# A two-layer hybrid decoder step: norms, recurrent unit, token shift, RWKV pairs and memory attention put in another order, with chunk transition matrices made ahead of the chunk loop

## The chip, the cores and the metric

The kernel runs on one core of one Trainium2 chip. Its time is the device time of one execution in microseconds (us). The core has five engines that run side by side and meet only at semaphores: TensorE (PE, matmuls, with PEld for its weight loads), VectorE (DVE), ScalarE (ACT), GpSimd (POOL) and SyncE (SP, which only issues DMAs). TensorE's clock is throttled: the profile gives the granted share of full speed, 1.00 for 2.4 GHz and 0.50 for 1.2 GHz.

## What is computed

One inference step of a two-layer decoder on a prompt of 1024 tokens and 8 single-token samples, width 1024. Layer 0 mixes with an RWKV-7 recurrence (8 heads of 64) beside an RG-LRU (width 512), layer 1 with stick-breaking attention. Each layer then adds a cross attention over 256 memory tokens (4 heads of 128) and a SwiGLU. Every sub-layer starts with an RMS norm. Cut to what the change touches:

```python
def rms_norm(x, g): return x * rsqrt(mean(x * x) + eps) * g

def rwkv_lru_mixer(h, ...):
    p_rw, p_x, p_gate = split(h @ w_in)
    xs = p_rw + mu * (prev_row(p_rw) - p_rw)             # token shift
    r, k, v, dw, da, dg = split(xs)
    log_w = -exp(-softplus(-(w0 + tanh(dw) @ w2)) - 0.5); a = sigmoid(a0 + da @ a2)
    kk = normalise_per_head(k * k_k); k = k * (1 + (a - 1) * k_a)
    def step(S, r, w, k, v, kk, a):                      # one token, one head, S is 64 x 64
        S = S * w + (S @ -kk) (x) (kk * a) + v (x) k
        return S, S @ r
    y = head_norm(scan(step)) * lnx_w + lnx_b + bonus;  out_rw = y * g
    log_a = -8 * gate_r * softplus(-lam);  a_t = exp(log_a)      # RG-LRU
    b_t = sqrt(-expm1(2 * log_a)) * (gate_i * xc)
    hs = scan(h = a_t * h + b_t);  out_lru = hs * gelu(p_gate)

def memory_xattn(h, k, v):
    q = rms_norm(h @ wq, qn);  return softmax(q @ k.T / sqrt(128)) @ v
```

## The kernel before

Features lie on the 128 partitions and tokens along the free axis; the 1024 prompt tokens and the 8 samples make rows of 1032. Every stage is a `phase`: each engine has its own instruction list, in the order in which the code writes it, and `wait_ge` on a semaphore is the only tie. An instruction that waits holds up all that stand behind it on its engine.

**Norms** (`norm_scalar`, `norm_tensor`, `norm_vector`, `norm_pool`; called by `project` six times, once ahead of each input projection of a layer's three parts). ScalarE squares the 8 rows into two alternating buffers, TensorE sums them over the partitions, then ScalarE rounds two weight tiles (`between()`, L397 or L612 in the profile), takes the root (L286, which needs a table load), VectorE inverts it (L324), TensorE spreads it (L303), and VectorE scales the 8 rows (L330). ScalarE rounds each to its high part (L289), and the low part is a subtraction (L311): even rows on VectorE, odd rows on GpSimd. Weights and rows are split into a high and a low part since matmuls take rounded operands.

**The recurrent unit** (`rg_lru`). For four feature tiles VectorE forms the argument of the root from tanh t as 2t/(1+t), with an add (L1036), a reciprocal (L1037) and a product (L1038).

**Token shift** (`token_shift`). VectorE walks over 14 rows, a difference of neighbouring tokens (L1123) and a multiply-add (L1124) each. GpSimd meanwhile fills the triangular masks for the pairs with 67 small instructions (L1138 to L1176).

**RWKV pairs** (`rwkv_pair`, a loop of four iterations, two heads each, with a barrier between iterations). The 1024 tokens are cut into 16 chunks of 64. A front makes the decays and the scaled R, K, V, A and kk. TensorE transposes four of them and forms five products of 64x64 blocks (`gram`), which VectorE masks. The inverse of a unit triangular 64x64 block is built in 5 levels (L1505, L1513, L1517; the products of a level are masked on GpSimd, L1273, taken by ScalarE, L1411, and added on VectorE, L1346 and L1347). Then G, mak·v and inv·prod are formed (L1527, L1536), `sample_step` advances the 8 samples (VectorE with five spreads on TensorE, L1545), and the chunk loop runs. In it one chunk is: TensorE's G·S (L1559), VectorE adds to give u (L1358), TensorE b·u (L1573), VectorE makes the next state S (L1362), with the y products and k·v (L1568 to L1570, L1576) between them. A tail norms y per head, adds the bonus and gates.

**Memory attention** (`memory_middle`, twice). After the keys and values are made, 16 units (4 heads by 4 groups of 256 queries) run: `scores` on TensorE (L1907), maximum on VectorE (L1825), two exponentials on ScalarE (L1760), normalising on VectorE (L1831), `turn` on TensorE (transposes, L1918), a copy on ScalarE (L1777), `values` on TensorE (L1929). The scores have two banks. The samples' scores (`score_sample`, L1818 and L1819, with `spread_sample`, L1896) stand behind units 0 to 7 on VectorE.

## Time and profile before

| | |
|---|---|
| median of three runs | 4378.31 us (4375.2 to 4384.27) |
| the profiled execution | 4379.75 us, its span 4378.1 us, mean granted clock 0.905 |
| TensorE busy | 3683.7 us, 84% of the span |
| VectorE, ScalarE, GpSimd busy | 1796.9, 1059.9, 1084.5 us |

| stage | stretch, us | length | TensorE busy | VectorE busy | GpSimd busy | clock |
|---|---|---|---|---|---|---|
| norm and projection, layer 0 | 28.6 to 309.9 | 281.3 | 264.8 | 17.1 | 62.2 | 0.97 |
| recurrent unit | 320.4 to 414.4 | 94.0 | 17.6 | 87.0 | 1.0 | 0.63 |
| token shift | 417.8 to 464.2 | 46.4 | 0 | 35.4 | 42.0 | 0.50 |
| RWKV pairs, four iterations | 466.2 to 1061.4 | 595.2 | 411.3 | 306.7 | 64.5 | 0.74 |
| memory attention, layer 0 | 1247.7 to 1376.5 | 128.8 | 99.5 | 66.2 | 9.5 | 0.96 |
| feed-forward, layer 0 | 1550.4 to 2326 | 775.6 | 757.8 | 563.8 | 564.9 | 0.98 |
| memory attention, layer 1 | 3382 to 3511 | 129.0 | 100.7 | 66.2 | 9.8 | 0.95 |
| feed-forward, layer 1 | 3572 to 4359 | 787.0 | 766.5 | 151.8 | 168.1 | 0.98 |

A stage ends when its last engine ends, so the busy time of a stage has to be set against its length, stage by stage. Line numbers (L1358) are those of the kernel before; where a helper writes many stages, the tile names tell which. Names of buffers that are reused are those of their owner: `pair_e_prev` in a matmul is the masked product that lies in that space.

### The profile page before, as it was taken

The page shows a single profiled execution, that of the slowest core. Times are in us where ns is not written, and L with a number is a line of the kernel's source. Part 1 is how long each engine was busy: PE and PEld are TensorE (multiplying, and loading weights), DVE is VectorE, ACT ScalarE, POOL GpSimd, SP SyncE. Part 2 cuts the span into 40 slices and gives each one's busy share as a digit, 9 for nine tenths or more (in the row PEclk, how much of TensorE's full clock was granted, in tenths as well). Part 3 has the DMA queues.
Part 4 walks back from the last instruction along what each step waited for, and adds up shares of the span by engine and source line. Part 5 has one row for each costly group of instructions (what it writes and reads, how often), then busy time and mean ns, then how long its engine had stood idle before and what let it go on. Part 6 is the DMA issues. An engine that isn't in the chain of part 4 may idle for free. (4 is left out here: it accounts for less than half of the span.)

```text
span 4378.1 us, 64120 instructions
## 1 busy us (share of the span) xinstructions
PE 3683.7 (84%) x26728; PEld 3057.3 (70%) x26728; DVE 1796.9 (41%) x2024; ACT 1059.9 (24%) x1562; POOL 1084.5 (25%) x580
## 2 busy tenths in 40 slices
PE   7981567767887789999998997888887779999998
PEld 6980446656756358888886995444476469999998
DVE  2009544554224057677773004666721531111112
ACT  3112121222223031111112113555523331111111
POOL 2111301110211047877773210000011022122221
PEclk8996767767999789999998998999998989999999
DMA  3110000001220947777762124777722111111111
GB/s 115 49 28 5 4 7 7 5 4 66 83 87 20 334 162 244 242 251 246 247 229 79 44 61 178 268 298 291 273 78 99 56 35 48 49 48 44 49 45 63
DMA packets 323639, 496.65 MB, mean 113 GB/s; under 512 B 24206, under 2 KB 219035, under 8 KB 322840
## 3 DMA queue, kind: packets, MB, share of 16 engines
q1 hardware_dynamic: 208256, 423.22, 27.3%
q10 hardware_dynamic: 115096, 69.29, 5.3%
q8 instruction: 219, 3.59, 0.3%
q14 instruction: 68, 0.56, 0.0%
HBM read 465.80 MB, written 26.68 MB: 112 GB/s over the span
## 5 line engine op out<-in xcount | busy, mean ns | idle before, releaser
L567 POOL TENSOR_TENSOR w_lo<-w_raw,w_hi 128x1024 fp32r<-128x1024 f32 (+1 forms) x136 | 317.2, 2333 | 900.0 <-ACT w_hi L612 900.0
L419 POOL TENSOR_TENSOR w_lo<-w_raw,w_hi 128x1024 fp32r<-128x1024 f32 (+1 forms) x78 | 168.3, 2162 | 1343.0 <-ACT w_hi L397 1343.0
L718 PE MATMUL ps<-h_ffn_hi,w_hi 128*128 128x344 f32 (+1 forms) x1760 | 444.8, 350 | 10.9 <-DVE h_ffn_lo L311 7.0
L718 PE MATMUL ps<-h_ffn_lo,w_hi 128*128 128x344 f32 (+1 forms) x1760 | 442.4, 349 | 0.0
L718 PE MATMUL ps<-h_ffn_hi,w_lo 128*128 128x344 f32 (+1 forms) x1760 | 441.1, 348 | 0.0
L612 ACT ACTIVATE w_hi<-w_raw 128x1024 fp32r<-128x1024 f32 (+1 forms) x136 | 140.8, 1036 | 1207.4 <-PE ps L718 1204.2
L606 POOL TENSOR_TENSOR k_ring<-k_ring,query_rows 128x1024 f32<-128x1024 f32 x160 | 399.6, 2522 | 2.1 <-DMA k_ring<-in_cache_sb_k 2.1
L656 DVE TENSOR_REDUCE cache_logits<-k_ring 128x16 f32<-128x1024 f32 x256 | 307.7, 1220 | 136.0 <-POOL k_ring L606 132.8
L718 PEld LDWEIGHTS ps<-h_ffn_hi,w_hi 128*128 128x128 f32 x1760 | 310.1, 189 | 47.9 <-issue 10.3
L718 PEld LDWEIGHTS ps<-h_ffn_lo,w_hi 128*128 128x128 f32 x1760 | 312.3, 189 | 27.8
L718 PEld LDWEIGHTS ps<-h_ffn_hi,w_lo 128*128 128x128 f32 x1760 | 309.1, 188 | 27.8
L718 PE MATMUL ps<-hidden_hi,w_hi 128*128 128x344 f32 (+1 forms) x880 | 222.0, 350 | 6.4 <-DVE hidden_lo L670 6.4
L718 PE MATMUL ps<-hidden_lo,w_hi 128*128 128x344 f32 (+1 forms) x880 | 221.7, 349 | 0.0
L718 PE MATMUL ps<-hidden_hi,w_lo 128*128 128x344 f32 (+1 forms) x880 | 221.5, 349 | 0.0
L676 DVE TENSOR_TENSOR residual<-ps,residual 128x1024 f32<-128x1024 f32 (+1 forms) x96 | 116.9, 1226 | 241.6 <-PE ps L718 241.6
L668 DVE TENSOR_TENSOR hidden_pair<-ps,hidden_pair 128x1024 f32<-128x1024 f32 (+1 forms) x44 | 54.0, 1227 | 373.7 <-PE ps L718 373.7
L718 PEld LDWEIGHTS ps<-hidden_hi,w_hi 128*128 128x128 f32 x880 | 155.4, 189 | 22.4 <-DVE hidden_lo L670 7.1
L2253 DVE TENSOR_TENSOR_SCAN unbroken<-unbroken,ones 128x128 f32<-128x128 f32 (+7 forms) x128 | 166.4, 1342 | 0.0
L718 PEld LDWEIGHTS ps<-hidden_lo,w_hi 128*128 128x128 f32 x880 | 155.8, 189 | 14.0
L718 PEld LDWEIGHTS ps<-hidden_hi,w_lo 128*128 128x128 f32 x880 | 155.4, 189 | 14.0
L2424 PE MATMUL ps<-v_ring,cache_weights 128*32 128x512 f32 x1024 | 150.2, 658 | 1.9 <-ACT cache_weights L2356 1.9
L2394 PEld LDWEIGHTS ps<-ident,beta 128*128 128x128 f32 x576 | 65.7, 148 | 103.9 <-issue 75.0
(497 smaller groups left out, 6849.0 us busy)
## 6 DMA issues: line engine op xcount, KB each, us to landing
k_ring<-in_cache_sb_k SPq DMA_DIRECT2D x256, 512.0 KB, 4.5
v_ring<-in_cache_sb_v SPq DMA_DIRECT2D x256, 512.0 KB, 6.3
w_raw<-in_w_ffn_gate ACTq DMA_DIRECT2D x44, 512.0 KB, 4.0
w_raw<-in_w_ffn_up ACTq DMA_DIRECT2D x44, 512.0 KB, 3.9
w_raw<-in_w_ffn_down ACTq DMA_DIRECT2D x40, 512.0 KB, 3.5
w_raw<-in_w_in_ab SPq DMA_DIRECT2D x22, 512.0 KB, 3.8
ahead_w<-in_w_ffn_gate SPq DMA_DIRECT2D x5, 2048.0 KB, 20.2
ahead_w<-in_w_ffn_up SPq DMA_DIRECT2D x5, 2048.0 KB, 19.9
```

The lines of the kernel that those rows point to most:

```text
L419: pool.tensor_tensor(W[m % 2].lo[:, :, :], raw[m % 2][:, :, :], W[m % 2].hi[:, :, :].bitcast(F32), ALU.subtract).then_inc(s.w_low, 1)
L567: eng.tensor_tensor(block_of(W[j % 2].lo, j), block_of(raw[j % 2], j), block_of(W[j % 2].hi, j).bitcast(F32), ALU.subtract).then_inc(s.w_l ...
L606: pool.tensor_tensor(kring[:, m % KR, :], kring[:, m % KR, :], qrows[:, m // PAGES % 2, :], ALU.mult).then_inc(s.pool_prod, 1)
L612: act.activation(block_of(W[j % 2].hi, j), block_of(raw[j % 2], j), ACT.Copy).then_inc(s.w_high, 1)
L656: dve.tensor_reduce(Z[:, b % 2, PAGES - 1 - p:512:PAGES], kring[:, m % KR, :].rearrange("p (h c) -> p h c", c=HD), AX.X, ALU.add).then_inc ...
L668: dve.tensor_tensor(split(whole), out_of(FIRST_PRODUCT[j]), split(gate), ALU.mult).then_inc(s.hid_raw, 1)
L676: dve.tensor_tensor(x, out_of(q), x, ALU.add).then_inc(s.added, 1)
L718: last = pe.matmul(ps[:, (q % slots) * nb + n, 0:w], wp, xp[:, n * w:(n + 1) * w], start=k == 0 and a == 0, stop=k == kt - 1 and a == 2)
L2253: dve.tensor_tensor_scan(back, back, g.ones[:, 0:1].to_broadcast([P, W]), 1.0, ALU.mult, ALU.mult).then_inc(s.scanned[h], 1)
L2394: last = pe.transpose(ps[:, t_bank(key), k * P:(k + 1) * P], beta[:, n % 2, h, 512 * c + k * P:512 * c + (k + 1) * P], g.ident[:, :])
L2424: last = pe.matmul(ps[32 * j:32 * j + 32, PV, :], at, vring[:, (m + o) % VR, half * 512:(half + 1) * 512], start=n == 0, stop=n == PAGES / ...
```

## The change

- **Norms.** Even rows are squared on ScalarE, odd rows on VectorE, into one buffer each. The root stands ahead of the two weight roundings. Every low part is split by columns, 640 on VectorE and 392 on GpSimd.
- **Recurrent unit.** With a the decay already at hand, 1 - a² = (1 + a²)·tanh, so the root's argument takes a square and one multiply-add, no reciprocal. The 67 mask instructions of GpSimd move here.
- **Token shift.** Nine of the fourteen differences (`POOL_ROWS`) are GpSimd's.
- **RWKV pairs.** In the front ScalarE's order changes (the square of kk first, the root ahead of the exponentials), GpSimd scales K and R, and the transposes come as V, K, A, kk in four banks. Only the first two of the five gram products are masked before the inverse begins; products 2 and 3 are issued ahead of level 1, product 4 inside it. After the levels one more product, G in token order (`gt_tok`), and from it per chunk a transition matrix `step` = I + G·b and an addend `added` = decay·(k·v + b·hh). `sample_step` follows. The chunk loop keeps all 16 states: a chunk is one product and one VectorE instruction. u is formed for eight chunks at once (after chunk 8 and after the loop), the y products follow it. The tail has one VectorE instruction fewer.
- **Memory attention.** The samples' scores are all taken ahead of the 16 units, while the value rows are made. The scores have a third bank, TensorE runs two units ahead, and `values` comes before `turn`.

The core of the diff:

```diff
-    for k in range(DT):
-        if k >= 2:
+    for k in range(0, DT, 2):
+        if k:
             act.wait_ge(s.summed, k - 1)
-        act.activation(room.sq[:, k % 2, :], g.X[:, k, 0:N], ACT.Square).then_inc(s.squared, 1)
-    between()
+        act.activation(room.sq[:, 0, :], g.X[:, k, 0:N], ACT.Square).then_inc(s.squared, 1)
     act.wait_ge(s.summed, DT)
     act.activation(room.rms[:, :], ps[0:32 * n, 6, 0:w], ACT.Sqrt, scale=1.0 / D, bias=g.epsc[0:32 * n, 0:1]).then_inc(s.rooted, 1)
+    between()
...
-def normed_low(eng, s, room, H, k):
+def normed_low(eng, s, room, H, k, cols, done):
     eng.wait_ge(s.high, k + 1)
-    eng.tensor_tensor(H.lo[:, k, :], room.sq[:, k % 2, :], H.hi[:, k, :].bitcast(F32),
-                      ALU.subtract).then_inc(s.low_pool if k % 2 else s.low_dve, 1)
+    eng.tensor_tensor(H.lo[:, k, cols], room.sq[:, k % 2, cols], H.hi[:, k, cols].bitcast(F32), ALU.subtract).then_inc(done, 1)
+LOW_DVE, LOW_POOL = slice(0, 640), slice(640, None)
...
+    for k in range(1, DT, 2):
+        if k >= 3:
+            dve.wait_ge(s.summed, k - 1)
+        dve.tensor_tensor(room.sq[:, 1, :], g.X[:, k, 0:N], g.X[:, k, 0:N], ALU.mult).then_inc(s.squared_dve, 1)
...
-        if k % 2:
-            normed_low(dve, s, room, H, k - 1)
+        if k:
+            normed_low(dve, s, room, H, k - 1, LOW_DVE, s.low_dve)
...
-                    link(dve.tensor_scalar(tmp[:, :], gr[:, k, :], 1.0, None, ALU.add))
-                    link(dve.reciprocal(tmp[:, :], tmp[:, :]))
-                    dve.scalar_tensor_tensor(gr[:, k, :], gr[:, k, :], 2.0, tmp[:, :], ALU.mult, ALU.mult).then_inc(s.under_root, 1)
+                    link(dve.tensor_tensor(tmp[:, :], xc[:, k, :], xc[:, k, :], ALU.mult))
+                    dve.scalar_tensor_tensor(gr[:, k, :], tmp[:, :], 1.0, gr[:, k, :], ALU.add, ALU.mult).then_inc(s.under_root, 1)
...
+                    if n in POOL_ROWS:
+                        j = POOL_ROWS.index(n)
+                        dve.wait_ge(s.pool_diff, j + 1)
+                        change = pdiff[:, j % 2, :]
+                    else:
+                        change = diff[:, n // 3 % 2, :]
+                        link(dve.tensor_tensor(change, row[:, PAD - 1:PAD - 1 + T], row[:, PAD:PAD + T], ALU.subtract))
...
+                pool.wait_ge(s.steps, 1)
+                for j, n in enumerate(POOL_ROWS):
+                    if j >= 2:
+                        pool.wait_ge(s.shifted, POOL_ROWS[j - 2] + 1)
+                    row = big[:, SHIFT_ORDER[n], :]
+                    pool.tensor_tensor(pdiff[:, j % 2, :], row[:, PAD - 1:PAD - 1 + T], row[:, PAD:PAD + T], ALU.subtract).then_inc(s.pool_diff, 1)
...
+GRAM_BANK = (4, 0, 2, 6, 6)
+U_AT = (8, 16)
...
+                pool.tensor_tensor(ks[:, :], ks[:, :], e_neg[:, :], ALU.mult).then_inc(s.pool_ready, 1)
+                pool.tensor_tensor(rs[:, :], rs[:, :], e_cum[:, :], ALU.mult).then_inc(s.pool_ready, 1)
...
+                def take_u(half):
+                    dve.wait_ge(s.u_made, half + 1)
+                    to = tokm(hh)[:, 4 * half:4 * half + 4, :, :]
+                    dve.tensor_tensor(to, ps[:, 4:6, 256 * half:256 * half + 256].rearrange("p h (t c) -> p t h c", c=HD), to, ALU.add).then_inc(s.u_taken, 1)
...
+                for cp in two:
+                    dve.wait_ge(s.m_made, cp + 1)
+                    dve.tensor_tensor(tokm(step)[:, :, cp, :], bank(cp), idb, ALU.add).then_inc(s.m_taken, 1)
+                for cp in two:
+                    dve.wait_ge(s.n_made, cp + 1)
+                    dve.tensor_tensor(tokm(added)[:, :, cp, :], bank(2 + cp), dend[:, cp:NC:2].unsqueeze(2).to_broadcast([P, TT, HD]),
+                                      ALU.mult).then_inc(s.n_taken, 1)
...
-                dve.wait_ge(s.g_taken, 6)
                 for c in range(NC):
-                    dve.wait_ge(s.u_made, c + 1)
-                    rows = slice(64 * (c % 2), 64 * (c % 2) + 64)
-                    if c >= 2:
-                        dve.wait_ge(s.y_made, c - 1)
-                    dve.tensor_tensor(u[rows, (c // 2) % 2, :, :], ps[rows, 4:6, 0:HD],
-                                      tokm(hh)[rows, c // 2, :, :], ALU.add).then_inc(s.u_taken, 1)
                     dve.wait_ge(s.s_made, c + 1)
-                    dve.wait_ge(s.decayed, c + 1)
-                    dve.scalar_tensor_tensor(S[:, (c + 1) % 2, :], ps[:, 6 + c % 2, 0:HD], dend[:, c:c + 1], S[:, 2, :],
-                                             ALU.mult, ALU.add).then_inc(s.s_taken, 1)
+                    after = states[:, (c + 1) * HD:(c + 2) * HD] if c + 1 < NC else S[:, 0, :]
+                    dve.scalar_tensor_tensor(after, ps[:, 6 + c % 2, 0:HD], dend[:, c:c + 1],
+                                             tokm(added)[:, c // 2, c % 2, :], ALU.mult, ALU.add).then_inc(s.s_taken, 1)
+                    if c == U_AT[0] + 1:
+                        take_u(0)
+                take_u(1)
...
+                pe.wait_ge(s.bonused, 1)
+                products(0)
+                pe.wait_ge(s.act_steps, 7)
+                products(1)
+                pe.wait_ge(s.tok_copied, 2)
+                products(2)
+                pe.wait_ge(s.pool_ready, 2)
+                products(3)
...
+                    if lvl == 1:
+                        pe.wait_ge(s.gram_taken, 8)
+                        products(4)
...
+                pe.wait_ge(s.g_taken, 6)
+                by_parity(0, [(gt_tok, b_tok)], s.m_made)
+                pe.wait_ge(s.g_taken, 8)
+                by_parity(2, [(k_tok, v_tok), (b_tok, hh)], s.n_made)
...
                 for c in range(NC):
-                    tt, cp = c // 2, c % 2
-                    cpr = slice(64 * cp, 64 * cp + 64)
-                    ub = (c // 2) % 2
                     cols = slice(c * C, (c + 1) * C)
                     if c:
                         pe.wait_ge(s.s_taken, c)
                     for h in two:
-                        hpr = slice(64 * h, 64 * h + 64)
-                        last = pe.matmul(ps[cpr, 4 + h, 0:HD], gt[hpr, cols], S[hpr, c % 2, :], start=True, stop=True)
-                    last.then_inc(s.u_made, 1)
-                    heads = [(slice(64 * h, 64 * h + 64), slice(tt * P + h * 64, tt * P + h * 64 + 64),
-                              u[cpr, ub, h, :], ps[64 * h:64 * h + 64, 6 + cp, 0:HD],
-                              ps[64 * h:64 * h + 64, c // 8, (c % 8) * C:(c % 8 + 1) * C],
-                              ps[64 * h:64 * h + 64, 2 + cp, tt * C:(tt + 1) * C]) for h in two]
-                    for hpr, m, _, new, y_s, y in heads:
-                        pe.matmul(y_s, S[hpr, c % 2, :], rs[hpr, cols], start=True, stop=True)
-                        pe.matmul(new, k_tok[cpr, m], v_tok[cpr, m], start=True, stop=False)
-                        pe.matmul(y, v_tok[cpr, m], mrk[cpr, m], start=True, stop=False)
-                    pe.wait_ge(s.u_taken, c + 1)
-                    for hpr, m, uh, new, _, y in heads:
-                        last = pe.matmul(new, b_tok[cpr, m], uh, start=False, stop=True)
+                        last = pe.matmul(ps[64 * h:64 * h + 64, 6 + c % 2, 0:HD], step[64 * h:64 * h + 64, cols], state(c, h), start=True, stop=True)
                     last.then_inc(s.s_made, 1)
-                    for hpr, m, uh, new, _, y in heads:
-                        last = pe.matmul(y, uh, mrb[cpr, m], start=False, stop=True)
-                    last.then_inc(s.y_made, 1)
+                    for h in two:
+                        last = pe.matmul(ps[64 * h:64 * h + 64, c // 8, (c % 8) * C:(c % 8 + 1) * C], state(c, h), rs[64 * h:64 * h + 64, cols],
+                                         start=True, stop=True)
+                    last.then_inc(s.ys_made, 1)
+                    if c == U_AT[0]:
+                        chunk_u(0)
+                    if U_AT[0] + 2 <= c < U_AT[0] + 6:
+                        pe.wait_ge(s.u_taken, 1)
+                        for n in two:
+                            chunk_y(2 * (c - U_AT[0] - 2) + n)
+                chunk_u(1)
+                pe.wait_ge(s.u_taken, 2)
+                for c in range(NC // 2, NC):
+                    chunk_y(c)
...
+                for b in range(NS):
+                    score_sample(b)
...
+                scores(1)
                 for u in range(PAIRS + 1):
-                    if u + 1 < PAIRS:
-                        scores(u + 1)
-                    if u < PAIRS:
-                        sample_part(u)
-                        turn(u)
+                    if u + 2 < PAIRS:
+                        scores(u + 2)
                     if u:
                         values(u - 1)
+                    sample_part(u)
+                    if u < PAIRS:
+                        turn(u)
```

VectorE, from the last level of the inverse into the chunk loop; before (`sample_step` between the levels and the loop; L1358 gives u, L1362 the state):

```order
L1347 TENSOR_TENSOR pair_lw<-ps,pair_lw 128x512 [waits xt_made] x2
L1601 TENSOR_TENSOR sample_tmp<-ident_5,sample_vec 128x512 [waits s8_in]
L1601 TENSOR_TENSOR sample_tmp<-ident_5,sample_vec 128x512 [waits dve]
L1615 TENSOR_TENSOR sample_prod<-sample_state,ps 128x512 [waits dve,spread_made]
...
L1628 TENSOR_REDUCE pair_tmp<-sample_prod 128x8 [waits dve]
L1358 TENSOR_TENSOR u<-ps,pair_k 64x128 [waits dve,u_made,g_taken]
L1362 SCALAR_TENSOR_TENSOR state<-ps,chunk_decay,state 128x64 [waits decayed,s_made]
L1358 TENSOR_TENSOR u<-ps,pair_k 64x128 [waits u_made]
```

and after (`pair_e_cum` holds the transition matrices, `pair_a` the addends, `pair_v` the states, `pair_k` u):

```order
L1388 TENSOR_TENSOR pair_lw<-ps,pair_lw 128x512 [waits xt_made] x2
L1397 MEMSET pair_v 128x64 [waits turned,copied]
L1400 TENSOR_TENSOR pair_e_cum<-ps,ident_5 128x8x64 [waits m_made] x2
L1403 TENSOR_TENSOR pair_a<-ps,chunk_decay 128x8x64 [waits n_made] x2
L1687 TENSOR_TENSOR sample_tmp<-ident_5,sample_vec 128x512 [waits exps,s8_in,copied,s_zero,n_taken]
...
L1716 TENSOR_REDUCE pair_tmp<-sample_prod 128x8 [waits dve]
L1413 SCALAR_TENSOR_TENSOR pair_v<-ps,chunk_decay,pair_a 128x64 [waits dve,s_made]
L1413 SCALAR_TENSOR_TENSOR pair_v<-ps,chunk_decay,pair_a 128x64 [waits s_made] x9
L1393 TENSOR_TENSOR pair_k<-ps,pair_k 128x512 [waits u_made]
L1413 SCALAR_TENSOR_TENSOR pair_v<-ps,chunk_decay,pair_a 128x64 [waits s_made] x5
```

The sample step now waits for the addends (`n_taken`), and u has left the chunk's round.

TensorE, one chunk of the loop before:

```order
L1559 MATMUL ps<-state_65,pair_kk_53 64x64 [waits s_taken]
L1559 MATMUL ps<-state_65,pair_kk_53 64x64
L1568 MATMUL ps<-pair_r_47,state_65 64x64
L1569 MATMUL ps<-residual_1 64x64
L1570 MATMUL ps<-pair_e_prev_57,residual_1 64x64
...
L1573 MATMUL ps<-u_66,residual_1 64x64 [waits u_taken]
L1573 MATMUL ps<-u_66,residual_1 64x64
L1576 MATMUL ps<-pair_e_neg_56,u_66 64x64 x2
```

and after, chunks 8 to 10, with u of the first eight chunks (L1628) and the first of the y products (L1636, L1637):

```order
L1648 MATMUL ps<-pair_v_50,pair_e_cum_56 64x64 [waits s_taken]
L1648 MATMUL ps<-pair_v_50,pair_e_cum_56 64x64
L1651 MATMUL ps<-pair_r_48,pair_v_50 64x64 x2
L1628 MATMUL ps<-pair_v_50,pair_kk_54 64x64 x16
L1648 MATMUL ps<-pair_v_50,pair_e_cum_56 64x64 [waits s_taken]
...
L1636 MATMUL ps<-pair_e_prev_58,residual_1 64x64 [waits u_taken]
L1637 MATMUL ps<-pair_e_neg_57,pair_k_49 64x64
```

Two waits for VectorE in a chunk have become one.

## Rows read from the trace of the kernel before

**Rows 1.** Stretches: length, busy PE, PEld, DVE, ACT, POOL (records), clock, DMA, GB/s.
```profile
417.80:464.20 46.40, 0.00 (x0) 0.00 (x0) 35.39 (x32) 3.30 (x3) 42.04 (x67) 0.50 0.04 11
466.20:497.00 30.80, 12.51 (x35) 7.50 (x36) 20.75 (x21) 12.66 (x13) 2.60 (x5) 0.61 0.04 9
516.00:547.20 31.20, 30.02 (x898) 29.46 (x896) 13.67 (x22) 5.97 (x10) 10.00 (x8) 0.90 0.01 4
547.20:563.60 16.40, 10.92 (x202) 7.06 (x202) 9.49 (x14) 3.82 (x7) 0.00 (x0) 0.98 0.04 10
563.60:591.70 28.10, 25.42 (x384) 22.42 (x384) 9.09 (x32) 5.23 (x16) 0.00 (x0) 0.50 0.03 6
1304.70:1376.50 71.80, 49.45 (x253) 33.06 (x251) 45.89 (x85) 31.53 (x93) 5.85 (x5) 1.00 0.01 5
```

**Rows 2.** Timeline of layer 1's first norm: start, length, engine, line, operation.
```profile
2337.19 1.99 ACT L397 ACTIVATE w_hi<-w_raw 128x1024 fp32r<-128x1024 f32 x2
2337.34 0.78 PE L298 MATMUL ps<-squares,ones 128*32 128x344 f32 x6 [0.22 <-ACT squares L283]
2340.49 0.54 ACT L286 ACTIVATE rms<-ps,eps 96x344 f32<-96x344 f32 x1
2349.69 1.23 DVE L311 TENSOR_TENSOR h_sb_lo<-squares,h_sb_hi 128x1032 fp32r<-128x1032 f32 x1
2350.93 2.39 POOL L311 TENSOR_TENSOR h_sb_lo<-squares,h_sb_hi 128x1032 fp32r<-128x1032 f32 x1 [7.98 <-ACT h_sb_hi L289]
```

**Rows 3.** Groups by line, recurrent unit: count, busy and mean, idle before.
```profile
L1037 DVE RECIPROCAL lru_tmp<-lru_tmp 128x1032 f32<-128x1032 f32 x4 | 26.4, 6603 | 0.1
L1036 DVE TENSOR_SCALAR lru_tmp<-gate_r 128x1032 f32<-128x1032 f32 x4 | 2.8, 698 | 2.3 <-ACT gate_r L1088 2.2
```

**Rows 4.** Groups by line, VectorE in the token shift.
```profile
L1124 DVE SCALAR_TENSOR_TENSOR rwkv_rows<-diff,params,rwkv_rows 128x1024 f32<-128x1024 f32 x14 | 18.0, 1285 | 0.5
L1123 DVE TENSOR_TENSOR diff<-rwkv_rows 128x1024 f32<-128x1024 f32 x14 | 17.6, 1254 | 0.0
```

**Rows 5.** Timeline, GpSimd's masks around VectorE's last operation of the token shift.
```profile
452.71 1.25 POOL L1166 TENSOR_SCALAR_AFFINE_SELECT masks<-masks 64x64 f32<-64x64 f32 x1
454.03 0.23 POOL L1168 TENSOR_SCALAR_AFFINE_SELECT masks<-masks 64x64 f32<-64x64 f32 x1
```

**Rows 6.** Timeline, VectorE and GpSimd ahead of the inverse's first level.
```profile
511.60 3.43 POOL L1273 TENSOR_TENSOR pair_tmp<-pair_cum,masks 128x512 f32<-128x512 f32 x2 [42.79 <-DVE pair_e_prev L1332]
512.27 1.63 DVE L1337 TENSOR_TENSOR pair_lw<-pair_lw,ident 128x512 f32<-128x512 f32 x1
516.55 0.69 DVE L1337 TENSOR_TENSOR pair_lw<-pair_lw,ident 128x512 f32<-128x512 f32 x1
```

**Rows 7.** Timeline, one turn of the chunk loop.
```profile
566.02 0.29 DVE L1358 TENSOR_TENSOR u<-ps,pair_k 64x128 f32<-64x128 f32 x1 [0.58 <-PE ps L1559]
566.37 0.48 PE L1573 MATMUL ps<-u,residual 64*64 64x64 f32 x4
566.90 0.28 DVE L1362 SCALAR_TENSOR_TENSOR state<-ps,chunk_decay,state 128x64 f32<-128x64 f32 x1 [0.58 <-PE ps L1573]
```

**Rows 8.** Timeline, TensorE's groups of 32 records in level 1.
```profile
515.78 2.00 PE L1505 MATMUL ps<-inverse,pair_tmp 64*64 64x64 f32 x32 [5.01 <-DVEq L1339]
522.73 1.15 PE L1513 MATMUL ps<-level_product,pair_lw 64*64 64x64 f32 x32
```

**Rows 9.** Stretch at the start of level 1: length, PE busy, clock, DMA, GB/s.
```profile
516.00:518.00 2.00, 1.77 (x32) 0.50 0.00 0
```

**Rows 10.** Timeline, VectorE at the first unit of the memory attention.
```profile
1304.75 0.69 DVE L1825 TENSOR_REDUCE stats<-ps 128x2 f32<-128x512 f32 x1 [14.31 <-PE ps L1907]
```

**Rows 11.** Groups by line, the units of the memory attention.
```profile
L1929 PE MATMUL ps<-mem_work,mem_v 128*128 128x256 f32 x64 | 16.4, 381 | 0.0
L1918 PE MATMUL ps<-ident,mem_work 128*128 128x128 f32 x64 | 10.5, 286 | 17.4 <-DVE mem_work L1831 17.4
L1818 DVE TENSOR_TENSOR products<-ps,cache_k 128x1024 f32<-128x1024 f32 x8 | 9.7, 1218 | 0.0
```

381 lines of the change are left out of this document (211 added, 170 removed).

## The prediction

> **What bounds the kernel now.** I began with the table of stages, because a busy share over the whole span hides that TensorE is idle or half used in exactly the stages that the change touches. The reader should see three things in [rows 1]: TensorE does no matmul at all during the token shift; in one of the four RWKV iterations the chunk loop alone takes 28.1 us at a granted clock of 0.50; and the second half of a memory attention takes 71.8 us although TensorE is modelled busy for 49.5 us of them. Then I read the timelines and the groups by line inside these stages for what ends last: in the norms ScalarE and then a VectorE/GpSimd alternation [rows 2], in the recurrent unit four reciprocals [rows 3], in the token shift GpSimd, where it shares something with VectorE [rows 4 to 6], in the chunk loop a TensorE to VectorE round trip at half clock [rows 7 to 9], in the memory attention VectorE's idle time ahead of the first unit, and then the round trip of each unit [rows 10, 11]. The feed-forward parts and the projections, most of the span, are bound by TensorE and don't change.
>
> **The norms (six of them).** Half of the squares go to VectorE, but each engine has one buffer, so a square still waits for the sum of its predecessor: I count nothing. What counts is ScalarE's queue. Before, two weight roundings (1.99 us) and a table load stand between the last square and the root: the last sum ends at 2337.34 + 0.78 = 2338.12, the root begins at 2340.49 [rows 2], 2.4 us later. The change puts the roundings behind the root, and the table load then runs while the sums run. Less 0.3 us for a chain of squares that gets no shorter, 2.1 us. The rounded weights come later, but TensorE needs normalised rows first, and those come 2.1 us earlier too. The low parts: before, GpSimd makes every second one whole in 2.39 us, VectorE the others in 1.23, and VectorE waits for GpSimd's buffer [rows 2], 2.45 us a row. After, VectorE does 640 of 1032 columns (1.23 x 640/1032 = 0.76) behind a 1.29 us product, with a gap some 2.15 us a row, and GpSimd's 392 columns (0.91) fit under the product. 8 x 0.3 = 2.4 us, of which I take 2, between 1.2 (the parts block one another) and 3.3 (no gaps). 6 x (2.1 + 2.0) = **25**, between 18 and 34.
>
> **The recurrent unit.** Four times add, reciprocal and product become two operations. The add is 0.70 and the reciprocal 6.60 [rows 3]; the product and the two new ones are priced like the plain two-input operation of [rows 4], 1.25. 4 x (0.70 + 6.60 + 1.25 - 2.50) = **24**. ScalarE's roots follow one behind and were waiting. The 67 mask operations of GpSimd come here too, beside VectorE; they took 42 us in the token shift under contention [rows 1], there is room for them in this stage (94.0 us in the table above), and they are short, so VectorE loses 0 to 2.
>
> **Token shift.** 46.4 us before [rows 1]; VectorE's 28 operations are 35.6 us [rows 4], and GpSimd's masks end it. The masks leave; nine of fourteen differences go to GpSimd, about 2.3 us each by [rows 2]'s 2.39 for 1032 columns. Are the two engines parallel? A 64-column mask takes 1.25 us beside VectorE's operations and 0.23 once they have stopped [rows 5]: GpSimd gets in only between two operations of VectorE. And where GpSimd's is the longer one, VectorE pays: 1.63 us beside two GpSimd products that together last 3.43 [rows 6], where the same operation alone takes 0.69. So they exclude one another, and the stage is a sum: 9 x 2.25 + 14 x 1.29 + 5 x 1.25 = 44.6, with the sample rows 45.5. Gain **1**, between 0 and 2. By the first of these rows alone, where VectorE looks unslowed, the stage would be VectorE's 24 us or so and the gain 18; that is a rival below. The Trainium skill, "SBUF — State Buffer", section "Who interferes with whom", says that a VectorE instruction with two inputs in SBUF and a GpSimd instruction that reads SBUF lock a shared read port for their whole length. By that rule the sum is mine, and the trace agrees (1.63 us for 0.69).
>
> **The RWKV pairs, four iterations.** Positions are from an iteration's start. Before, transposes and gram products start at 30.8, level 1 of the inverse at 49.8, the levels end at 81.0, the loop runs from 97.4 to 125.5 [rows 1]. The new order lets TensorE turn V as soon as it is copied and K once GpSimd has scaled it; level 1 needs only two of five masked products. Laid out with the durations of before, level 1 starts at about 35 (14.6 earlier), of which level 2 keeps 12.8, since level 1 now also holds the last gram product and waits for two masks. GpSimd's two products (2.3 each) beside VectorE cost some 3.5 us there and are in that figure. Then work comes in: 256 more records for the products that make the transition matrices (32 records in 1.15 us [rows 8], less where groups overlap, so 8 to 9 us), their copies to SBUF, and the sample step, whose first two fills (1.5 us) used to hide. The step itself (the 10 us ahead of the loop, in the 16.4 of [rows 1]) stays in front of the loop. The loop starts at 94.3: 3.1 us gained of the 14.6.
>
> The loop before is two half turns a chunk: VectorE start to TensorE start 566.37 - 566.02 = 0.35, TensorE to VectorE 566.90 - 566.37 = 0.53 [rows 7]; 2 x 0.88 x 16 = 28.2, as measured. After there is one: 16 x 0.88 = 14.1. What was under the chain comes out of it: two groups of 32 records for u, one take of 0.7, and 128 records for y, half of them inside the loop where about 1.4 us hide. 32 records take 2.00 us at a granted clock of 0.50 and 1.15 later in the same stretch [rows 8, 9]. At half clock 2.0 + 2.6 + 2.0 + 0.8 + 4.0 = 11.4, the loop 25.5; at full clock 1.2 + 0.9 + 1.2 + 0.8 + 2.3 = 6.4, and 20.5. The loop before ran at 0.50 throughout, behind a sample step in which TensorE hardly works; that step still stands there, and in the new loop TensorE works less of a turn, so I take half clock: 2.6 gained, 1.0 more for a copy that was behind the loop, 0.8 for one VectorE operation fewer in the tail. 3.1 + 2.6 + 1.0 + 0.8 = 7.5 an iteration, 4 x 7.5 = **30**, between 18 (the start gains nothing) and 50 (full clock).
>
> **The memory attentions (two).** Before, a unit is a serial round of 71.8/17 = 4.2 us [rows 1]. After, three score banks let TensorE run two units ahead, and its own work bounds it: four records each of scores and values (16.4/16 = 1.03, scores alike) and turns (10.5/16 = 0.66) [rows 11], 2.7 us by modelled durations, which overlap; I take 2.5. The eight sample scores go ahead of the loop: 8 x (1.22 + 1.22) = 19.5 us of VectorE (a product [rows 11] and a sum of the same size), which stood idle for 14.3 us ahead of 1304.75 [rows 10]; they start when the first spread arrives, at about 1292, so the loop starts 8.4 later. 8.4 + 16 x 2.5 + 6 (sample values and picks) + 4 (drain) = 58.4 against 71.8; 13.4, say 14 with what the samples no longer take from the units. 2 x 14 = **28**, between 18 and 37.
>
> **Sum.** 25 + 24 + 1 + 30 + 28 = 108. The profiled execution took 4379.75 (its span is 4378.1), so 4271.75; the median of the runs, 4378.31, is 1.4 below it, so **4270** on the median.
>
> **The rivals.** (a) The engines don't exclude one another: token shift 18, norms 8 more, the pairs 4 x 3.5; 108 + 17 + 8 + 14 = 147, 4231. For it: VectorE's unslowed operations beside the masks [rows 4]; against: [rows 6]. Chance 0.1. (b) The transition matrices don't pay: the products and the exposed sample step eat the earlier start and the pairs gain 0 to 2 an iteration; 108 - 26 = 82, 4296. For it: TensorE is nearly always busy in the levels [rows 1], so 256 records more can't hide. Chance 0.15. (c) Slower: the clock. After 5.01 us of idling TensorE was at 0.50, and 32 records then took 2.00 for 1.15 [rows 8, 9]. Level 1 now has two waits for masks inside it. If the clock stayed low from level 2 to the loop, 37 us of work would take between 2.00/1.15 = 1.74 times and twice as long: 27 to 37 us an iteration, 108 to 148 in all, 4378 to 4418. It decides from 27 us an iteration, that is, only if all the levels of all iterations run at half clock. Against it: the levels before are back at full speed within 7 us [rows 8], and their whole stretch is granted 0.90 [rows 1]. Chance 0.05. (d) The memory unit stays a round trip, because a turn still waits for VectorE, which first does the next unit's maximum: 4.2 us a unit, and 8.4 later, a loss of 12 for each instead of 14 gained: 108 - 28 - 24 = 56, 4322. Against it: with three banks that maximum's scores are there a unit earlier. Chance 0.05.
>
> **How the numbers follow.** The forecast has 0.65, with a range of its own from 4240 to 4300 by the bounds above (not all at one end). With (a) and (b) the range is 4228 to 4305; (c), (d) and the far ends are left out, 0.17. About 0.2%, 9 us, is what a measurement of this kernel can tell from no change. Slower by more needs (c) at its upper end: 0.03; within, its lower end or two rivals together: 0.03; faster 0.94.
>
> **What would show it.** Each norm's root right behind the last sum, and about 2.15 us a row after it; no reciprocal of 6.6 us; token shift near 45 us with VectorE waiting for GpSimd (near 27 would be (a)); level 1 at about 35 us of an iteration, the loop at 94, a chunk of 0.88 us and granted clock 0.50; memory units of 2.5 us after a start that is 8 us later. Level products at 0.50 past level 2 would be (c). I am wrong most easily in the pairs, where a gain of 12 us and a cost of 11 stand against each other.

## The result, and the profile after

The changed kernel takes 4222.34 us (median of four runs, 4216.73 to 4224.41) against 4379.2 for the kernel before on the same chip: a ratio of 0.9643, with a 95% interval of 0.9628 to 0.9657. That is faster, as forecast, but by 157 us where 109 were forecast, and 6 us below the range of 4228 to 4305. The profiled execution (4222.24, span 4220.5, mean granted clock 0.919) divides the gain so; each length runs from a stage's first to its last instruction in the two traces, that of a norm from ScalarE's first square (VectorE's first stands 1.0 us ahead of it in the two feed-forward norms of the kernel after):

| stage | before | after | gain | forecast |
|---|---|---|---|---|
| six norms, ScalarE's first square to last low part, sum | 244.5 | 214.5 | 30.0 | 25 |
| recurrent unit | 94.0 | 71.0 | 23.0 | 24 |
| token shift | 46.4 | 38.7 | 7.8 | 1 |
| RWKV pairs | 595.3 | 529.5 | 65.8 | 30 |
| two memory attentions | 257.9 | 226.6 | 31.3 | 28 |
| sum | | | 157.9 | 108 |

The spans differ by 157.6, so these five account for the whole. Three stand within 5 us of the forecast; the pairs are the miss, with the token shift behind them. Stretches of the kernel after, columns as in [rows 1] (length; busy PE, PEld, DVE, ACT, POOL; clock; DMA; GB/s): the token shift, and then one iteration of the pairs, which starts at 431.3, cut at level 1, at the end of the levels, at the chunk loop and at its end:

```profile
390.99:429.65 38.66, 0.00 (x0) 0.00 (x0) 38.34 (x23) 3.30 (x3) 23.83 (x9) 0.50 0.05 14
431.31:466.80 35.49, 22.22 (x322) 18.07 (x322) 27.99 (x27) 15.99 (x19) 13.63 (x14) 0.75 0.04 9
466.80:501.50 34.70, 31.85 (x960) 31.24 (x960) 17.61 (x28) 5.97 (x10) 10.01 (x8) 0.90 0.02 4
501.50:526.90 25.40, 19.77 (x458) 14.29 (x458) 12.50 (x20) 4.78 (x8) 0.00 (x0) 0.88 0.03 7
526.90:543.30 16.40, 13.56 (x321) 11.16 (x321) 5.82 (x18) 1.02 (x1) 0.00 (x0) 0.67 0.05 11
543.30:560.94 17.64, 9.70 (x29) 5.55 (x29) 8.19 (x7) 3.09 (x4) 0.00 (x0) 0.81 0.01 2
```

Level 1 starts 35.5 us into the iteration (forecast about 35; 49.8 in [rows 1]) and the loop at 95.6 (forecast 94.3; 97.4 before). Up to there the forecast held; over the four iterations the loop starts 1.5 to 2.5 us earlier than before (forecast 3.1). The loop then takes 16.4 us where 25.5 were forecast and 28.1 are in [rows 1]. That is 9.1 us in each of four iterations, 36 in all, which is the miss.

Inside the loop (timeline of the kernel after; the columns are those of [rows 7]): L1648 is the chunk's one product, L1413 its VectorE instruction, L1651 the state part of y, L1628 u for eight chunks, L1636 and L1637 the other parts of y.

```profile
534.01 0.48 PE L1648 MATMUL ps<-pair_v,pair_e_cum 64*64 64x64 f32 x4 [0.17 <-DVE pair_v L1413]
...
534.45 1.11 PE L1628 MATMUL ps<-pair_v,pair_kk 64*64 64x64 f32 x30
534.54 0.28 DVE L1413 SCALAR_TENSOR_TENSOR pair_v<-ps,chunk_decay,pair_a 128x64 f32<-128x64 f32 x1 [0.58 <-PE ps L1648]
535.35 0.42 PE L1648 MATMUL ps<-pair_v,pair_e_cum 64*64 64x64 f32 x4
...
535.82 0.28 DVE L1413 SCALAR_TENSOR_TENSOR pair_v<-ps,chunk_decay,pair_a 128x64 f32<-128x64 f32 x1 [1.00 <-PE ps L1648]
...
536.69 0.28 DVE L1413 SCALAR_TENSOR_TENSOR pair_v<-ps,chunk_decay,pair_a 128x64 f32<-128x64 f32 x1
...
539.18 0.28 DVE L1413 SCALAR_TENSOR_TENSOR pair_v<-ps,chunk_decay,pair_a 128x64 f32<-128x64 f32 x1 [0.43 <-PE ps L1648]
539.89 0.28 DVE L1413 SCALAR_TENSOR_TENSOR pair_v<-ps,chunk_decay,pair_a 128x64 f32<-128x64 f32 x1 [0.44 <-PE ps L1648]
```

From L1413 to L1413 is a chunk: 536.69 - 535.82 = 0.87, as forecast from [rows 7]; later 539.89 - 539.18 = 0.71, with sixteen records of y in it. The u group of 32 records ends at 535.56 after a start at 534.29 and lengthens its chunk to 1.28, by 0.4 and not by the 2.0 that I took from [rows 8]. The clock changes on the way (the same kernel, TensorE alone; length, busy, clock, DMA, GB/s):

```profile
535.00:536.00 1.00, 0.99 (x28) 0.50 0.05 16
...
537.00:538.00 1.00, 1.00 (x40) 0.63 0.00 0
538.00:540.00 2.00, 1.96 (x67) 1.00 0.00 0
```

So this loop runs at half clock for its first twelve chunks and at full clock from there.

### The profile page after: what moved, and what is told of

It reads as the page before. It is cut to its first block and busy times, and to the rows that moved or that the text cites. A ratio compares the mean times of both kernels' runs of the same rounds, so it can differ in the third digit from the quotient of the medians.

```text
span 4220.5 us, 65582 instructions
## 1 busy us (share of the span) xinstructions
PE 3659.1 (87%) x27496; PEld 3039.1 (72%) x27496; DVE 1798.4 (43%) x1979; ACT 1024.3 (24%) x1494; POOL 1127.3 (27%) x641
## 5 line engine op out<-in xcount | busy, mean ns | idle before, releaser
L2487 PEld LDWEIGHTS ps<-ident,beta 128*128 128x128 f32 x576 | 65.8, 148 | 103.8 <-issue 75.4
```

What stands on the lines that cost most here:

```text
L2487: last = pe.transpose(ps[:, t_bank(key), k * P:(k + 1) * P], beta[:, n % 2, h, 512 * c + k * P:512 * c + (k + 1) * P], g.ident[:, :])
```

## The experiments

The pairs of runs that leave their code unchanged differ by up to 4 us (529.5 to 533.6), so below that only rows and not totals are read.

**1 and 2. Does the order of small matmuls set their rate?** u's matmuls alternate between the two halves of the partitions that they read; the levels', from which I had priced them, do each half twice before the other. Each of these matmuls leaves two records in the trace. In the first run u goes head by head, in the second the levels alternate.

```diff
-                    for at, cp, hp, cols, tt, h in blocks(half):
+                    for at, cp, hp, cols, tt, h in sorted(blocks(half), key=lambda b: b[2].start):
```

> The two groups that make u (32 records each, chunk_u) go through the heads one after the other, so that the 16 matmuls in a row read the same half of the partitions; nothing else changes. Theory A (record rate: TensorE issues 64x64 matmuls twice as fast where neighbours read different halves of the partitions): the first group goes from 27.6 ns a record to about 53, the second from 14.5 to about 28, the chunk loop from 16.3 us to 17.5, the whole 4222 to 4227. Theory B (the loop was shorter than forecast only because its clock rose): the rates don't move by more than 2 ns, the whole stays at 4222.

```diff
+        def alternating(half):
+            both = list(blocks(half))
+            for n in range(0, 16, 4):
+                yield from (both[n], both[n + 2], both[n + 1], both[n + 3])
...
-                        for at, cp, hp, _, tt, h in blocks(b):
+                        for at, cp, hp, _, tt, h in alternating(b):
...
```

> In the levels of the inverse, and in mak.v, gt_tok and inv.prod, the order of the 64x64 matmuls is swapped so that neighbours read different halves of the partitions; the work is the same. Theory A (record rate): groups of 32 records from 28 ns to about 14.5 ns a record at full clock, a level from 5.8 us to about 4 (then bound by the copies and adds between the groups), an iteration shorter by 8 to 12 us, the whole 4222 to about 4180. Theory B (only the clock sets the rate): 28 ns stays, the whole stays at 4222.

Head by head, u's second group takes 0.93 us for 31 records where the changed kernel's last 30 took 0.64; from start to start over all 32 records that is 26 ns a record against 17, and in the first group, at half clock, 47 against 31. The loop took 16.7 to 17.5 us instead of 16.2 to 16.6, the whole 4228.72. Timeline of the changed kernel, and of this run:

```profile
540.51 0.64 PE L1628 MATMUL ps<-pair_v,pair_kk 64*64 64x64 f32 x30
```
```profile
542.88 0.93 PE L1628 MATMUL ps<-pair_v,pair_kk 64*64 64x64 f32 x31
```

The levels didn't move: 29 ns a record before and after the swap, the pairs 529.6, the whole 4226.14. So theory A was right for u and wrong for the levels. Reading another half is not enough.

**3. The clock.** Extra matmuls keep TensorE busy in the sample step.

```diff
+                    for _ in range(5):
+                        pe.matmul(ps[:, 5, 0:P], g.ident[:, :], g.ident[:, :], start=True, stop=True)
```

> Five extra 128x128 matmuls of the identity, whose result nobody reads, behind each of the five spreads of the sample step, so that TensorE works while VectorE does that step. Theory B (the clock): the granted clock is 1.00 when the chunk loop starts, a chunk takes 0.72 us instead of 0.87 from the first one on and the first u group 0.65 instead of 1.3; the loop goes from 16.3 us to about 14, the whole 4222 to about 4212. Theory A alone (the clock matters little): the loop stays within 0.5 us of 16.3, and the whole is 4222 or a little longer by what the extra matmuls delay.

The clock was 1.00 when the loop began, and fell to 0.50 within it (stretches of that run, TensorE):

```profile
528.40:529.40 1.00, 0.73 (x16) 1.00 0.00 0
529.40:531.00 1.60, 1.16 (x20) 0.59 0.04 10
531.00:533.00 2.00, 1.65 (x24) 0.50 0.00 0
```

The loop took 16.1 to 16.2 us. Over all the runs that leave the loop as it is it takes 16.1 to 16.7, so no gain shows; the whole was 4219.78. The clock that was carried into the loop didn't stay there: TensorE worked 0.73 of the 1.00 us from 528.4, shortly before it fell. What a loop at full clock throughout would take stays open.

**4. Token shift.** All differences on VectorE.

```diff
-POOL_ROWS = [n for n in range(len(SHIFT_ORDER)) if n % 3]
+POOL_ROWS = []
...
```

> Token shift only: all fourteen differences on VectorE, none on GpSimd. If the two engines exclude one another (the forecast's reading): VectorE's 28 operations at 1.25 us plus 1.6 give 36.5 us, 2 us less than the 38.7 with nine of them on GpSimd; the whole 4220. If they run side by side: the nine differences come on top of what VectorE did, and the stage grows by 5 to 11 us; the whole 4227 to 4233.

The stage took 35.53 us, 3.1 less than with GpSimd's help. Groups by line of the changed kernel and of this run, columns as in [rows 4]:

```profile
L1199 POOL TENSOR_TENSOR pool_diff<-rwkv_rows 128x1024 f32<-128x1024 f32 x9 | 23.8, 2664 | 44.5 <-DVE rwkv_rows L1166 33.5 <-DVE rwkv_rows L1182 11.1
L1181 DVE TENSOR_TENSOR diff<-rwkv_rows 128x1024 f32<-128x1024 f32 x5 | 12.9, 2573 | 0.0
...
L1182 DVE SCALAR_TENSOR_TENSOR rwkv_rows<-diff,params,rwkv_rows 128x1024 f32<-128x1024 f32 x5 | 11.0, 2192 | 0.2
```
```profile
L1182 DVE SCALAR_TENSOR_TENSOR rwkv_rows<-diff,params,rwkv_rows 128x1024 f32<-128x1024 f32 x14 | 18.0, 1284 | 0.5
L1181 DVE TENSOR_TENSOR diff<-rwkv_rows 128x1024 f32<-128x1024 f32 x14 | 17.1, 1218 | 0.0
```

A difference on VectorE takes 2.57 us beside GpSimd and 1.22 without. The engines exclude one another, rival (a) is out, and this edit of the change loses time in its stage. The whole of this run, 4225.62 where 4220 were expected, doesn't show it: its pairs, which are unchanged, took 533.6.

**5. Which neighbours overlap.** The gram products, G, M and N are put in an order in which neighbours read different halves; mak.v and inv.prod likewise, though each of their matmuls also writes the half that it reads; gt_tok alternates banks alone.

```diff
-                    for h in two:
-                        hp = slice(64 * h, 64 * h + 64)
-                        for c in range(NC):
+                    for c in range(NC):
+                        for h in two:
+                            hp = slice(64 * h, 64 * h + 64)
...
-                    for cp in two:
-                        cpr = slice(64 * cp, 64 * cp + 64)
-                        for tt in range(TT):
-                            for h in two:
+                    for tt in range(TT):
+                        for h in two:
+                            for cp in two:
+                                cpr = slice(64 * cp, 64 * cp + 64)
...
```

> Swapping the order in the levels left their 29 ns a record, swapping it in u moved 17 to 26 and 31 to 47; u's neighbours also write different PSUM banks, the levels' don't. Here the order of the other 64x64 groups is swapped. Gram products, G (L1586), M and N (L1607): neighbours alternate both the half that they read and the bank that they write. mak.v and inv.prod (L1597, first and third group): the same, but each matmul reads and writes the same half. gt_tok (L1597, second group): only the bank alternates. Theory A (overlap wants both, another half and another bank): 27 to about 15 ns in the first set, 30 to 15 in the second, 30 stays in the third. Rival C (matmuls whose read and written half are the same never overlap): 15, 30 and 30. Theory B (only the clock): 27, 30, 30. By A an iteration loses up to 2.6 us ahead of level 1 and 4 behind the levels, as far as the takers keep up: 4222 to between 4198 and 4215.

The first two gram groups, and mak.v, in the timeline of this run, and the first gram group of the changed kernel:

```profile
459.37 1.16 PE L1542 MATMUL ps<-pair_kk,pair_a 64*64 64x64 f32 x64
460.35 1.11 PE L1542 MATMUL ps<-pair_a,pair_kk 64*64 64x64 f32 x64
...
501.81 2.02 PE L1601 MATMUL ps<-residual,pair_e_cum 64*64 64x64 f32 x62
```
```profile
459.40 1.74 PE L1542 MATMUL ps<-pair_kk,pair_a 64*64 64x64 f32 x58
```

From start to start the gram products fell from 27 to 15 ns a record, G to 16, M to 20 or less, N from 28 to 15; L1601 stayed at 30 and more in all three groups. These are rival C's numbers, but not its words: the matmuls of the levels, each of which reads and writes the same half, do overlap, two at a time. Timeline of the changed kernel, where one product of a level (L1575) passes into the next (L1571):

```profile
477.30 0.22 PE L1571 MATMUL ps<-level_product,pair_lw 64*64 64x64 f32 x1
477.30 0.22 PE L1575 MATMUL ps<-pair_lw,level_product 64*64 64x64 f32 x1
477.36 0.22 PE L1571 MATMUL ps<-level_product,pair_lw 64*64 64x64 f32 x1
477.36 0.22 PE L1575 MATMUL ps<-pair_lw,level_product 64*64 64x64 f32 x1
```

Every 58 ns two records start, one of the old product and one of the new. Where a group of L1560 runs out in the same trace, its last three records, all of matmuls that read and write one and the same half, start alone, also 58 ns apart (480.10, 480.16, 480.22). There are four combinations of a half that is read and a half that is written, and what goes with the rate in all these groups is how many of them stand close together. With two it is 26 to 32 ns a record, whether they share the half that is read (the gram products before the swap, u head by head) or no half (the levels, mak.v). With all four it is 14 to 17, and 20 in M. No run has a group of just two combinations that read different halves and write the same one, so for those this count and a rule by the half that is read aren't told apart.

The pairs took 526.4, 3.1 less, and the whole 4218.6: within the spread of single runs. In the first iteration level 1 waits 1.80 us for VectorE behind the shorter gram products and starts 0.4 us earlier. An order that keeps u in a single bank was not tried.

**6. What hides in the loop.** u and y stand behind it.

```diff
-                    if c == U_AT[0]:
-                        chunk_u(0)
-                    if U_AT[0] + 2 <= c < U_AT[0] + 6:
-                        pe.wait_ge(s.u_taken, 1)
-                        for n in two:
-                            chunk_y(2 * (c - U_AT[0] - 2) + n)
+                chunk_u(0)
                 chunk_u(1)
...
```

> u of all chunks and all y products behind the chunk loop instead of inside it from chunk 8 on. If the products inside the loop lie under the chunk's round trip: the loop itself is 16 x 0.87 = 13.9 us, behind it come two u groups (0.6 to 1.0 each), two takes (1.4) and sixteen y (2.6 at full clock, more below), in all 19 to 20 instead of 16.3, the whole 4222 to about 4236. If nothing was hidden there: 16.3 and 4222.

The loop with what follows it took 18.1 us in two iterations and 20.0 and 20.1 in the others, the pairs 543.8 (14.3 more), the whole 4235.0. The two kinds of iteration differ by the clock; the first and the second loop of this run, stretches:

```profile
525.53:543.70 18.17, 14.53 (x321) 11.55 (x321) 5.83 (x18) 1.02 (x1) 0.00 (x0) 0.62 0.03 7
662.76:682.85 20.09, 16.64 (x321) 13.51 (x321) 5.83 (x18) 1.02 (x1) 0.00 (x0) 0.50 0.03 7
```

So 1.5 to 2 us of the products lie under the chunks' round trips, and the other 2 us go with a clock that stays at half.

**7. Both assumptions of the forecast at once.** As in 6, and u (edited as in 1) and y stay in one half as long as they can.

```diff
...
-                for c in range(NC):
+                for c in (*range(0, NC, 2), *range(1, NC, 2)):
                     chunk_y(c)
```

> u and y behind the chunk loop as in the run y_after_loop, and in the order that stays in one half of the partitions: u head by head, y first for the even chunks and then for the odd ones. These are the two things that the forecast's 25.5 us for the loop took for granted. If the miss is explained by them, what stands behind the chain of 13.9 us is 64 records of u and 128 of y at 27 ns (full clock) to 48 ns (half), that is 5.2 to 9.2 us, two takes of 0.7 and some 0.5 of latencies, and the loop takes 21 to 25 us, against 18.1 to 20.1 in y_after_loop; the whole 4240 to 4257. If the order matters only in the middle of the loop: 18 to 20 and 4235.

The loop took 24.2 to 24.3 us in all four iterations, the pairs 568.6, the whole 4261.74. The forecast was 25.5 for the loop and 595.3 - 30 = 565 for the pairs. Stretches of this run, the chain and what stands behind it, and the two groups of y there:

```profile
527.30:541.30 14.00, 11.31 (x139) 8.49 (x141) 4.53 (x16) 0.17 (x1) 0.00 (x0) 0.50 0.04 10
541.30:551.80 10.50, 9.11 (x188) 8.71 (x185) 1.33 (x3) 0.85 (x1) 0.00 (x0) 0.50 0.01 2
```
```profile
L1636 PE MATMUL ps<-pair_e_prev,residual 64*64 64x64 f32 x64 | 6.6, 316 | 1.4 <-DVE pair_k L1393 1.4
L1637 PE MATMUL ps<-pair_e_neg,pair_k 64*64 64x64 f32 x64 | 6.6, 311 | 0.0
```

The clock never rises in these loops. The 14.0 us chain and the 10.5 us behind it stand against the forecast's 14.1 and 11.4. The agreement of the pairs is in part chance: the loops are 1.2 us shorter than forecast, and the rest of an iteration is 2 us longer than in the changed kernel.

**8. R scaled later**, and **9. the pairs as before** in the changed kernel.

```diff
+                pool.wait_ge(s.ready, 2)
                 pool.tensor_tensor(rs[:, :], rs[:, :], e_cum[:, :], ALU.mult).then_inc(s.pool_ready, 1)
...
```

> GpSimd scales R only when VectorE has made A and kk; the rest is unchanged. If the two engines exclude one another, VectorE's product of A with the decay, which took 3.27 us beside GpSimd against 1.24 alone, falls to under 2.2, A's transposes and level 1 start 1 to 1.6 us earlier in each iteration, the pairs get 4 to 6 us shorter and the whole is about 4217. If they don't, the product keeps its length, and the whole stays at 4222 or grows by up to 4 because R is late for its products.

> Everything of the change but the pairs, which are the code of before. If the stages add up as the traces show them, the pairs take 595 us again and the whole 4222 + 66 = 4288. If a part of the 66 us came from elsewhere (masks and rows that are ready earlier, the clock that the stage ahead leaves), less.

Timeline, the product of A with the decay in the changed kernel and with R later:

```profile
451.35 3.35 POOL L1298 TENSOR_TENSOR pair_r<-pair_r,pair_e_cum 128x1032 f32<-128x1032 f32 x1
452.51 3.28 DVE L1348 TENSOR_TENSOR pair_a<-pair_a,pair_e_neg 128x1032 f32<-128x1032 f32 x1
```
```profile
452.77 1.23 DVE L1346 TENSOR_TENSOR pair_a<-pair_a,pair_e_neg 128x1032 f32<-128x1032 f32 x1
```

3.28 us became 1.23, level 1 starts at 31.5 to 35.7 instead of 34.2 to 39.9 (both from the scaling of kk), the pairs took 520.5, 9 less where 4 to 6 were expected, and the whole 4206.19. The rest of the 16 us isn't shown to be this edit's: between the two memory attentions, in code that it leaves alone, this run took 1986.1 us, the other runs with the same code there 1992.0 to 1996.0. GpSimd's help on R had stood in the way of VectorE's path to level 1. With the old pairs the stage took 592.1 and the whole 4287.53, as expected.

**10 and 11. The norms.** The roundings ahead of the root again, or whole low parts by row again.

```diff
-    act.wait_ge(s.summed, DT)
-    act.activation(room.rms[:, :], ps[0:32 * n, 6, 0:w], ACT.Sqrt, ...).then_inc(s.rooted, 1)
     between()
+    act.wait_ge(s.summed, DT)
+    act.activation(room.rms[:, :], ps[0:32 * n, 6, 0:w], ACT.Sqrt, ...).then_inc(s.rooted, 1)
```

> The six norms with ScalarE's two weight roundings ahead of the root again, as before the change; the split squares and the split low parts stay. By the forecast's working the root is 2.1 us earlier in a norm, 12.6 us in all: 4222 to 4235. The trace of the changed kernel gives more, 18 us from the first square to the first scaled row over the six norms, since in three of them the spread behind the reciprocal is also shorter: 4240. If the roundings are merely moved and hold up the rounded rows instead, under 6 us: 4228.

```diff
...
-        if k:
-            normed_low(dve, s, room, H, k - 1, LOW_DVE, s.low_dve)
+        if k % 2:
+            normed_low(dve, s, room, H, k - 1, slice(None), s.low_dve)
...
-    for k in range(DT):
-        normed_low(pool, s, room, H, k, LOW_POOL, s.low_pool)
+    for k in range(1, DT, 2):
+        normed_low(pool, s, room, H, k, slice(None), s.low_pool)
```

> The six norms with whole low parts by row again, even rows on VectorE and odd ones on GpSimd; all else as changed. By the forecast 2 us a norm, 12 in all: 4222 to 4234. If the split's gain came from the earlier root alone: 4222.

The six norms sum to 228.1 and 229.2 us against 214.5, 13.6 and 14.7 more, the wholes are 4235.22 and 4236.2. Some 3 us of each sum is the spread of the inverted root (L303), which in the profiled run of the changed kernel ran at a higher clock in three norms, and in these two runs at 0.50 or close to it in all. So the place of the root itself is worth 10.5 and the split of the low parts 11.6, all of it behind the first scaled row: about 20.8 us to the last low part instead of about 18.85 in every norm.

**12. Three edits together**: R later (8), no differences on GpSimd (4), and the gram, G, M and N order of (5).

> The changed kernel with three edits that the runs suggest: R scaled on GpSimd only behind A and kk (9 us in the pairs when alone), all differences of the token shift on VectorE (3 us when alone), gram products, G, M and N in the order that alternates halves and banks (3 us when alone). If the gains add: 4222 - 15 = 4207. If the earlier gram products only move a wait to VectorE's masks: 4210.

4207.47 us (4206.52 to 4210.08), a ratio to the kernel before of 0.9613 (0.9597 to 0.9629). The pairs take 516.5 and the token shift 35.5, together 16.2 less than in the changed kernel; the loop still 16.1 to 16.7. The gains add as expected. It isn't below the single 4206.19 of (8), where the stretch between the memory attentions took 1986.1 us; here it took 1996.0.

## Why the prediction was wrong

**The step that failed** is the price of u and y in the chunk loop, "at half clock 2.0 + 2.6 + 2.0 + 0.8 + 4.0 = 11.4, the loop 25.5". What stood beside the chain came to 16.4 - 14.1 = 2.3 us. Three things were wrong in it, and (6) and (7) separate the first two.

- The row. [rows 8] is a group whose matmuls have two of the four combinations of read and written half, and overlap two at a time. u and y have all four: 28 to 31 ns a record at half clock and 15 to 17 at full, where the levels have 29 at full. Keeping the products behind the loop and changing their order alone moved it from 18.1 to 20.1 (6) to 24.3 (7). Against the loops of (6) at 0.50, the clock of (7), the order is worth 4.2 us; the rest is the clock.
- What hides. I let 1.4 us of the products hide in the round trips; moving all of them behind the loop cost 1.9 to 3.7 us (6 against the changed kernel), of which about 2 are the clock in the longer ones.
- "I take half clock" was right for twelve of the sixteen chunks of the loop shown. With u in it TensorE works nearly all of 534 to 538 (0.99 us of 535 to 536), and the clock rises within 537 to 538. In (7), where nothing fills the chain, it stays at 0.50 to the end. Carrying a full clock into the loop gave nothing that shows (3). My other end, full clock, gave 20.5 with the same wrong row, so the range of the pairs (18 to 50) didn't reach 65.8 either.

With the first two assumptions built into the kernel, and the clock then at half throughout, the loop takes 24.2 to 24.3 us for the 25.5 forecast. That settles the cause.

**Token shift.** The exclusion held, the size of GpSimd's part did not. I took 2.25 us a difference from a row of another form [rows 2], a rounded output; GpSimd's first two differences, beside VectorE's short sample operations, took 1.98 and 1.92. Three rows of the steady state (two differences on GpSimd, one on VectorE) take 8.06 us, from 407.07 to 415.13, the starts of every second GpSimd difference; VectorE's four operations are 1.22 + 3 x 1.28 = 5.06 of it by their lengths in (4), which leaves 1.5 for each of GpSimd's. 9 x 0.75 = 6.75 of the 6.8 missed. The moved differences still cost 3.1 us net (4): the stage gained because the masks left.

**The norms** gained 5 more than forecast: the low parts' 2 us a norm held (20.8 to 18.85), and the front, ScalarE's first square to first scaled row, gave 18.4 instead of 12.6. Run 10 divides it: 10.5 by the root's place (forecast 12.6), 3.1 by the spread's clock, and 4.8 with the roundings still ahead of the root, which leaves only the split of the squares (2.7 if the feed-forward norms are counted from VectorE's first square). That split I had counted at nothing. Timeline of layer 1's first norm after:

```profile
2216.18 0.54 ACT L285 ACTIVATE rms<-ps,eps 96x344 f32<-96x344 f32 x1 [1.02 <-PE ps L298]
2216.62 1.99 ACT L404 ACTIVATE w_hi<-w_raw 128x1024 fp32r<-128x1024 f32 x2
...
2219.11 2.46 PE L303 MATMUL ps<-rms,ident 96*128 96x344 f32 x6 [2.99 <-DVE rms L331]
```

The root stands ahead of the roundings, and the spread behind it takes 2.46 us at a granted clock of 0.78 (3.81 us at 0.50 in the trace of before): a gain I hadn't counted, in two norms and in part in a third. It isn't tied to the place of the root: in (11) the root also stands ahead, and the spread takes 3.6 to 3.8 us in all six. A feed-forward norm has its root 3.6 and 4.1 us earlier, since there more stood between.

**Recurrent unit and memory** went as forecast. The recurrent unit gained 23.0 of 24. VectorE's samples end and the first maximum starts 8.8 us later in the stage (forecast 8.4), with the idle stretch of [rows 10] filled, and the loop of units then runs from 1209.84 to 1258.26, 48.4 us for 50. VectorE in the timeline of the kernel after, the first sample score and the first maximum,

```profile
1188.84 1.22 DVE L1905 TENSOR_TENSOR products<-ps,cache_k 128x1024 f32<-128x1024 f32 x1 [1.41 <-PE ps L1949]
...
1209.84 0.69 DVE L1914 TENSOR_REDUCE stats<-ps 128x2 f32<-128x512 f32 x1
```

and, in the groups by line of its units,

```profile
L2011 PE MATMUL ps<-ident,mem_work 128*128 128x128 f32 x64 | 10.4, 287 | 1.2 <-DVE mem_work L1920 1.2
```

TensorE's wait for the normalised scores is 1.2 us in all, 17.4 in [rows 11]; rival (d) is out. **Rival (b)** is out by a wide margin, though its premise held: the loop starts only 2 us earlier. **Rival (c)** too: the stretch of the levels is granted 0.90 on average, as before.

## What to carry to other kernels

Price a group of small matmuls by a row in which neighbours stand to one another as they will, and not by one of the same shape: how many combinations of read and written half they had moved the time by two. Before GpSimd is given a share of VectorE's work, look whether the two lock each other out; then the share pays only off VectorE's path, and here twice it didn't. Where a chain is cut to one round trip, count what can lie under the trip before adding the rest behind it.
